# A hybrid decoder layer: the first stage (turn, norm, input projection, indexer) rebuilt

**Profile.** The page is one execution under the profiler, slowest core; times in us unless marked ns, Lnnn a source line. Parts: engine busy times, 40 slices in busy tenths (PEclk is TensorE's granted clock), DMA queues, the critical chain, the costliest instruction groups (busy, mean ns, idle before and its releaser), DMA issues.

```text
span 3104.7 us, 46438 instructions
## 1 busy us (share of the span) xinstructions
PE 2927.8 (94%) x18618; PEld 2682.9 (86%) x18618; DVE 1583.0 (51%) x2294; ACT 1028.8 (33%) x1315; POOL 210.5 (7%) x302
## 2 busy tenths in 40 slices
PE   5998999999999999999998997889999999979996
PEld 4666768888999999999998984788999999979995
DVE  1004106535787878787845341355555555553334
ACT  3101114433444444444444232333232323233332
POOL 0100301110111111111000000000000000000002
PEclk9999999989999999999999998899999999989998
DMA  4741635445555555555545557444555555535553
GB/s 147 145 115 55 183 122 180 160 156 170 145 142 150 136 149 137 150 136 151 137 132 160 136 214 250 145 128 143 149 149 149 149 149 149 144 103 151 151 151 101
DMA packets 691822, 455.44 MB, mean 147 GB/s; under 512 B 13342, under 2 KB 660990, under 8 KB 685566
## 3 DMA queue, kind: packets, MB, share of 16 engines
q1 hardware_dynamic: 679796, 414.59, 46.7%
q0 software_dynamic: 8944, 30.47, 3.8%
q10 hardware_dynamic: 3004, 9.30, 0.8%
HBM read 427.81 MB, written 26.51 MB: 146 GB/s over the span
## 4 chain that ended last, share of the span: by engine, by line
PE 91%; DVE 3%; DMA 2%; ACT 2%; issue 1%; POOL 0%; POOLq 0%; SPq 0%; ACTq 0%; DVEq 0%
PE psum L576 16%; PE psum L579 16%; PE psum L573 16%; PE psum L565 7%; PE psum L755 4%; PE psum L1098 3%; PE psum L1099 3%; PE psum L1100 3%; PE psum L909 2%; PE psum L760 2%; PE psum L647 1%; PE psum L887 1%; PE psum L1000 1%; PE psum L890 1%; PE psum L883 1%; DMA ring<-in_w_in 1%
## 5 line engine op out<-in xcount | busy, mean ns | idle before, releaser
L1240 DVE TENSOR_TENSOR w_low<-ring,w_high 128x2048 fp32r<-128x2048 f32 x262 | 606.6, 2316 | 371.2 <-ACT w_high L1740 371.1
L1740 ACT ACTIVATE w_high<-ring 128x2048 fp32r<-128x2048 f32 x264 | 504.1, 1911 | 615.7 <-PE psum L579 479.3
L576 PE MATMUL psum<-x_high,w_low 128*128 128x320 f32 x3328 | 525.6, 310 | 8.5 <-DVE w_low L1240 8.5
L573 PE MATMUL psum<-x_high,w_high 128*128 128x320 f32 x3328 | 528.6, 311 | 2.9 <-ACT w_high L1740 2.9
L576 PEld LDWEIGHTS psum<-x_high,w_low 128*128 128x128 f32 x3328 | 499.7, 189 | 9.1 <-DVE w_low L1240 9.0
L573 PEld LDWEIGHTS psum<-x_high,w_high 128*128 128x128 f32 x3328 | 495.9, 188 | 6.1 <-ACT w_high L1740 3.4
L579 PE MATMUL psum<-h_low,w_high 128*128 128x320 f32 x2880 | 451.7, 309 | 0.0
L579 PEld LDWEIGHTS psum<-h_low,w_high 128*128 128x128 f32 x2880 | 429.9, 188 | 0.0
L565 PE MATMUL psum<-h,ring 128*128 128x320 f32 x896 | 245.7, 437 | 7.5 <-DMA ring<-in_w_in 7.5
L565 PEld LDWEIGHTS psum<-h,ring 128*128 128x128 f32 x896 | 172.0, 192 | 80.5 <-issue 10.9
L1098 PE MATMUL psum<-y_high,w_down_high 128*128 128x320 f32 x704 | 219.5, 312 | 16.1 <-DVE w_low L1619 16.1
(11 more groups left out here) (380 smaller groups left out, 3390.0 us busy)
## 6 DMA issues: line engine op xcount, KB each, us to landing
ring<-in_w_in SPq DMA_DIRECT2D x128, 1024.0 KB, 5.5
ring<-in_w_up SPq DMA_DIRECT2D x88, 1024.0 KB, 5.6
ring<-in_w_down SPq DMA_DIRECT2D x64, 704.0 KB, 4.7
ring<-in_w_xk SPq DMA_DIRECT2D x16, 1024.0 KB, 5.1
ring<-in_w_xv SPq DMA_DIRECT2D x16, 1024.0 KB, 5.1
ring<-in_w_out SPq DMA_DIRECT2D x16, 1024.0 KB, 5.8
ring<-in_w_xq SPq DMA_DIRECT2D x16, 1024.0 KB, 5.8
ring<-in_w_xo SPq DMA_DIRECT2D x16, 1024.0 KB, 5.9
```

The costliest lines, as they stand in the source:

```text
L573: mm(out, w_hi[:, j % 2, k, :], x_hi[:, k, :], start=k == 0, stop=False)
L576: mm(out, w_lo[:, j, k, :], x_hi[:, k, :], start=False, stop=False)
L1240: V.tensor_tensor(w_lo[:, j], ring[:, j], w_hi[:, j % 2].bitcast(FP32), ALU.subtract).then_inc(N.slab_lo, 1)
L1740: F(w_hi[:, j % 2], ring[:, j], ACT.Copy).then_inc(N.slab_hi, 1)
```

**Old kernel.**

| what | before |
|---|---|
| median of 3 runs (lowest to highest) | 3107.33 us (3107.12 to 3107.55) |
| profiled execution: time, span | 3106.26 us, 3104.7 us |
| PE busy, share of span | 2927.8 us, 94% |
| DVE busy / ACT busy / POOL busy | 1583.0 / 1028.8 / 210.5 us |
| chain that ended last, by engine | PE 91%, DVE 3%, DMA 2%, ACT 2% |
| plain fp32 tiles (L565), matmul records, busy | 896, 245.7 us |
| DMA, mean over the span | 147 GB/s |

**Reference program.**

```python
def rms_norm(x, g):
    xf = x.astype(jnp.float32)
    y = xf * lax.rsqrt(jnp.mean(xf * xf, axis=-1, keepdims=True) + EPS)
    return (y * g.astype(jnp.float32)).astype(x.dtype)

def indexer_scores(iq, iw, ik):
    qk = jnp.einsum('bthd,bsd->bths', iq, ik, preferred_element_type=jnp.float32) * (IDX_DIM ** -0.5)
    return jnp.einsum('bths,bth->bts', jax.nn.relu(qk), iw.astype(jnp.float32))
...
    h = rms_norm(x, p['g_pre_mix'])
    z = jnp.einsum('btd,de->bte', h, p['w_in'])
    q, k, v, iq, iw, ik, hq, hf, hi, hg, ga, gb = jnp.split(z, splits, axis=-1)
...
    m = rms_norm(mem, g_mem)
    mk = jnp.einsum('bmd,de->bme', m, w_xk).reshape(B, M, X_HEADS, X_HEAD_DIM)
```

**Modification.** x is turned as its row blocks land (plain transposes, four chunks a bank). The root of the mean square is brought to all partitions by a product of ones with a diagonal matrix, and VectorE makes h from x, the gain and that row. Tiles 0 and 1 stay plain fp32; tiles 2 to 31 use three products with split slabs, and so do the index keys and weights (80 columns in one product). Values come out with channels on partitions and are turned by transposes. Memory turning, index scores, page scores and top-k stand between tiles. The rounded h is saved to DRAM (`xh_dram`) and read back ahead of the recurrent stage; its low part stays. The memory rows, most constants and part of the parameters are loaded later or from other queues. The score table `toep` and several buffers lie elsewhere.

```diff
             for j in range(R):
                 sp.dma_start(ring[:, j], w_in[:, :, O_IQ + j * P:O_IQ + (j + 1) * P]).then_inc(slab_ready[j], 16)
-            sp.wait_ge(N.row_T, 3 * KD)
-            sp.dma_start(w_ik[:, :, 0:80], w_in[:, :, O_IW:O_IW + 80]).then_inc(N.wik_loaded, 16)
-            sp.dma_start(w_ik[:, :, 80:144], w_in[:, :, O_IK:O_IK + 64]).then_inc(N.wik_loaded, 16)
+            sp.dma_start(w_ik[:, :, 0:64], w_in[:, :, O_IK:O_IK + 64]).then_inc(N.wik_loaded, 16)
+            sp.dma_start(w_ik[:, :, 64:80], w_in[:, :, O_IW:O_IW + 16]).then_inc(N.wik_loaded, 16)
+            sp.dma_start(consts[:, 2 * P:NCONST], const_dram[:, 2 * P:NCONST]).then_inc(N.const_loaded, 16)
...
+            def rows_T(m):
+                rows = TOK[m][1]
+                pe.wait_ge(rows_loaded[m], 16)
...
+                        last = tr(bank(2 + i % 6)[:, c * rows:(c + 1) * rows], x_rows[0:rows, m, f * P:(f + 1) * P],
+                                  ident[0:rows, 0:rows])
...
-            for f in range(KD):
...
-                    last = tr(bank(f % 2)[:, t0:t0 + rows], x_rows[0:rows, m, fc], ident[0:rows, 0:rows])
...
-                    last = mm(bank(2 + f % 2)[:, t0:t0 + rows], x_rows[0:rows, m, fc], diag[0:rows, m, 0:rows],
...
-                    last = mm(bank(4 + f % 2)[:, m * P:(m + 1) * P], m_rows[:, m, fc], diag[:, 3 + m, :],
...
+            for m, (t0, rows) in enumerate(TOK):
+                last = mm(bank(1)[:, t0:t0 + rows], ones[0:rows], diag[0:rows, m, 0:rows], start=True, stop=True)
...
+            for n in range(2):
+                pe.wait_ge(slab_ready[n], 16)
+                for k in range(KD):
+                    if n == 0:
+                        pe.wait_ge(N.h_ready, k + 1)
+                    last = mm(bank(n)[:, 0:T], ring[:, n, k, :], hT[:, k, :], start=k == 0, stop=k == KD - 1)
+                last.then_inc(N.slab_used, 1)
+
+            def tile(n):
+                pe.wait_ge(N.bank_free, n - 1)
+                pe.wait_ge(N.in_hi, IN_FIRST + 4)
+                three_products(n % R, n - B_SPLIT + 1, h_lo, N.in_lo, IN_FIRST + 4, chunks=n == 2).then_inc(N.slab_used, 1)
...
-            project(B_IQ, 8, hT)
...
-            project(B_K, 4, hT)
-            for j in range(R):
-                project_rows(16 * (B_V // R + 1), j, B_V + j + FREE - 1, hT, TOK)
...
-            project(B_QQ, 16, hT)
...
+            for n in range(2, B_K):
+                tile(n)
...
+            memory_T(range(4))
+            index_keys()
+            memory_T(range(4, 8))
+            for n in range(B_K, B_MEM):
+                tile(n)
+                if n == B_K:
+                    index_weights()
+                if B_V + 1 <= n <= B_V + KVH:
+                    values_T(n - B_V - 1)
+                if B_K + 1 <= n <= B_K + 8:
+                    index_scores(2 * (n - B_K - 1))
+                    index_scores(2 * (n - B_K - 1) + 1)
+                if n == B_QQ + 1:
+                    index_pages()
+                if n == B_QQ + 2:
+                    sample_scores(0)
+                    sample_scores(1)
+                if B_QQ + 3 <= n <= B_QQ + 8:
+                    sample_sum(n - B_QQ - 3)
+                    sample_scores(n - B_QQ - 1)
...
+            for f in range(KD):
+                dve.wait_ge(N.rows_act, f // 4 + 1)
+                V.scalar_tensor_tensor(hT[:, f], xT[:, f], G_PRE_MIX[:, f:f + 1], rstd, ALU.mult, ALU.mult)\
+                    .then_inc(N.h_ready, 1)
+            low(2)
+            low(3)
+            dve.wait_ge(N.h_ready, KD)
+            dve.wait_ge(N.slab_used, 2)
+            for q in range(4):
+                c = slice(4 * q, 4 * q + 4)
+                dve.wait_ge(N.in_hi, IN_FIRST + q + 1)
+                V.tensor_tensor(h_lo[:, c], hT[:, c], x_hi[:, c].bitcast(FP32), ALU.subtract).then_inc(N.in_lo, 1)
...
+            for n in range(8):
+                index_head(2 * n)
+                index_head(2 * n + 1)
+                low(B_K + 3 + n)
...
+            def tile(n, dst):
+                act.wait_ge(N.slab_used, n + 1)
+                slab_high((n + 2) % R, 16 * ((n + 2) // R + 1))
+                evacuate(n, dst)
...
+            evacuate(0, iqT[:, 0])
+            evacuate(1, iqT[:, 1])
+            act.dma_start(m_rows, mem_rows_of).then_inc(rows_loaded[3], 16)
+            act.wait_ge(N.x_evac, 8)
+            act.wait_ge(N.rows_act, 4)
+            act.dma_start(xt_dram, xT).then_inc(N.xT_saved, 16)
...
+            act.dma_start(xh_dram, x_hi.bitcast(FP32)).then_inc(N.xh_saved, 16)
...
+            def input_back(q):
+                act.dma_start(x_hi[:, 4 * q:4 * q + 4].bitcast(FP32), xh_dram[:, 4 * q:4 * q + 4]).then_inc(rows_loaded[q], 16)
...
-            pool.wait_ge(N.row_T, 3 * KD)
+            pool.wait_ge(N.xT_saved, 16)
+            G.memset(ikz, 0.0).then_inc(N.idx_zero, 1)
+            G.memset(iq_s, 0.0).then_inc(N.idx_zero, 1)
+            pool.wait_ge(N.m_T, 8)
             for i in range(DB * NPG):
```

More of the change, by code:

```diff
@@ L458, in _ @@
             for m, (_, rows) in enumerate(TOK):
-                sp.dma_start(x_rows[0:rows, m, :], x_rows_of[m]).then_inc(N.x_loaded, 16)
-            sp.dma_start(m_rows, mem_rows_of).then_inc(N.mem_loaded, 16)
+                sp.dma_start(x_rows[0:rows, m, :], x_rows_of[m]).then_inc(rows_loaded[m], 16)
+            for g, r0, src in parameter_rows(A)[8:]:
+                sp.dma_start(par_rows[r0:r0 + src.shape[0], g, :], src).then_inc(N.par_loaded, 16)
             def slab(s, j, src):
@@ L556, in _, with three_products @@
             mm, tr = nc.tensor.matmul, nc.tensor.transpose
-            def project(s0, tiles, rhs, n=T):
-                with pe.Fori(0, tiles // R) as it:
-                    for j in range(R):
[L562 to L568, removed]
+            def three_products(j, n, lo, split, count, b=None, chunks=False):
                 out = bank(j % 2 if b is None else b)[:, 0:T]
@@ L576, in three_products @@
                     mm(out, w_lo[:, j, k, :], x_hi[:, k, :], start=False, stop=False)
-                pe.wait_ge(split, count)
+                if not chunks:
+                    pe.wait_ge(split, count)
                 for k in range(KD):
+                    if chunks and k % 4 == 0:
+                        pe.wait_ge(split, count - 3 + k // 4)
                     last = mm(out, w_hi[:, j % 2, k, :], lo[:, k, :], start=False, stop=k == KD - 1)
@@ L638, in project_split @@
                         pe.wait_ge(N.bank_free, it * R + s0 + j + FREE - 1)
[L639 to L649, removed]
@@ L653, in _ @@
+            pe.wait_ge(N.ident_loaded, 16)
+            rows_T(0)
+            rows_T(1)
             pe.wait_ge(N.par_loaded, PAR_DMAS * 16)
             for g, rows in enumerate(PAR_ROWS):
[L655 to L658, removed]
@@ new lines, in index_keys, with index_weights @@
+            def index_keys():
+                pe.wait_ge(N.side_low, 1)
+                out = bank(2)[0:80, 0:T]
+                for w, x in ((w_ik_hi, x_hi), (w_ik_lo, x_hi), (w_ik_hi, h_lo)):
+                    for k in range(KD):
+                        last = mm(out, w[:, k, :], x[:, k, :], start=w is w_ik_hi and x is x_hi and k == 0,
+                                  stop=x is h_lo and k == KD - 1)
+                last.then_inc(N.ik_mm, 1)
+            def index_weights():
+                pe.wait_ge(N.ik_evac, 5)
+                pe.wait_ge(N.setup_evac, 2)
+                for m in range(2):
+                    tr(bank(7)[:, m * H:(m + 1) * H], iwT[0:H, m * P:(m + 1) * P], ident[0:H, 0:H])
+                mm(bank(7)[:, 64:64 + NS], const("heads_of", H), iwT[0:H, SEQ:T], start=True, stop=True)\
+                    .then_inc(N.setup_mm, 1)
@@ new lines, in index_scores, with values_T @@
+            def index_scores(n):
+                qt, j = n // 8, n % 8
+                pe.wait_ge(N.idx_zero, 2)
+                pe.wait_ge(N.m_evac, 8)
+                if n >= 5:
+                    pe.wait_ge(N.idx_free, n - 4)
+                kk = P * (qt + 1)
+                mm(bank(2 + n % 5)[:, 0:2 * kk], iqT[:, j, qt * P:(qt + 1) * P], ikz[:, :, 0:kk],
+                   start=True, stop=True).then_inc(N.idx_mm, 1)
+            def values_T(j):
+                pe.wait_ge(N.bank_free, B_V + j + 1)
+                if j:
+                    pe.wait_ge(N.v_evac, j)
+                else:
+                    pe.wait_ge(N.iw_evac, 2)
+                for m, (t0, rows) in enumerate(TOK):
+                    last = tr(bank(7)[0:rows, m * P:(m + 1) * P], vT[:, j, t0:t0 + rows], ident)
+                last.then_inc(N.v_T, 1)
@@ L719, in sample_scores, with index_pages @@
+            def index_pages():
+                pe.wait_ge(N.idx_free, 16)
+                pe.wait_ge(N.dup_ready, 1)
+                for i in range(4):
+                    for q in range(4):
```

(218 more changed lines are left out.)

344 lines of the change are left out of this document (146 added, 198 removed).

**After the run.** Change in run time: -4.7%.

The changed kernel takes 2962.35 us (median of 4 runs, 2959.19 to 2963.65) beside 3107.44 us of the kernel before on the same chip: the ratio is 0.9532, 95% interval 0.9515 to 0.9548. That is 145 us less.

What follows compares the result with a forecast made beforehand. TensorE was taken to set the pace up to the memory products: 26 + 228.5 + 45 = 299.5 us, with 12 us of stalls near 311, 140 us earlier; with some 5 us from the recurrent stage, 2962 us (8 in 10: 2932 to 2995).

Steps and rivals of the forecast that it cites:

- The first projection starts near 26 us: Front of the first stage: x turned as rows land, memory rows off the path to the root; first projection near 26 us.
- Thirty tiles at 7.04 us: Projection tiles of the first stage: 30 of three products at 7.04 us; with two plain ones at 8.63 us, 228.5 us.
- Side work between the tiles, 45 us: First stage: index and page work moved between tiles, without VectorE's chain, plus memory transposes and index keys, together 45 us.
- DMA stalls, 12 us: First-stage tiles: save of x, memory load, second save and bias table fall between tiles wanting slabs every 7 us; 12 us stalls.
- The strongest way to end slower, five holds of 33 us: First stage: slabs queue behind those transfers, five holds of 33 us cost 166 us, time about 3116 us; chance of slower 0.03.
- The recurrent stage wins 5 us: Recurrent stage: the split of h is read back instead of made anew, winning some 5 us.

**Why the prediction was right, and where its steps were not.**

The main cause of the 145 us: TensorE, which sets the end, has 117.8 us less to do in the first stage (397.0 us busy up to the memory stage before, 279.2 us after), and it stands 25.8 us less there. Three parts are shown by undoing each alone in the changed kernel: plain fp32 tiles and index keys cost 33.5 us more, h by products on TensorE 27.1 us more, the index work in one block 16.0 us more. That is 77 us, if one adds them. The other 68 us are read from the two traces alone. The root of the mean square is there 18 us earlier: its spreading starts at 17.0 us, and the turning behind the root started at 35.0 us. That turning took 58.3 us; besides 28.3 us of products for h it held some 30 us for x and the memory rows. What follows the root now takes 3.5 us, and the memory's transposes 3.3 us between the tiles, which is 23 us less. What is left, some 27 us, is the value tiles (10.97 us each while rows were written out, 8.6 us as plain columns), the index keys (17.4 us before, 8.6 us as one plain product of 80 columns), and a hold of 7.5 us by a slab in the kernel before with a lower clock behind it. No run undoes one of these alone.

The prediction said 2962 us (2932 to 2995), and 2962.35 was measured. That the total agrees to 0.4 us is luck, since errors cancelled: the memory stage starts at 308.0 us in place of 311, and the later stages give 1.5 us in place of 5.

- *The first projection starts near 26 us.* It started at 20.55 us, 5.5 us earlier; the 26 was an estimate with no row of the new front behind it. VectorE makes h at about the pace of the products, as said: the two plain tiles took 18.6 us instead of 17.3.
- *Thirty tiles at 7.04 us.* Right: the tiles in the first stage last as long as those of the recurrent stage did, and splitting, 2.3 us on VectorE and 1.9 us on ScalarE a tile, made PE wait in one place only, the last 2.4 us of the one hold, behind the late slab's landing. The Trainium skill, "FP8 and Floating Point Precision", section TensorE Precision Notes, says that true fp32 takes four passes through the array. The rows come near that: one product of a tile takes 2.35 us and the plain tile 8.62 us, 3.7 times as much, so three products win 1.58 us.
- *Side work between the tiles, 45 us.* It was about 40 us (308.0 - 20.55 - 18.6 - 211.2 - 15.2 for the hold - 2.5 at the end), and 2.6 us of that is a lower clock behind the hold.
- *DMA stalls, 12 us.* The size was near, one hold of 15.2 us, but the step behind it failed twice, so the size is luck too. The piece of 33.23 us in the chain of waits was read as a hold of PE. It is the flight of a slab, and the tiles that ran meanwhile are in it; the waits of the kernel before show how long PE really stood:

```profile
PE psum L565 <- DMA ring<-in_w_in: 7.5, 1, 7.5
```

  The same list has four long waits of PE ahead of the memory stage (23.8, 9.1, 9.0 and 7.5 us), where the prediction counted three. And the blame went to the save of x, a second save and small transfers, with the bias table as one of several. In the changed kernel the bias store is the cause: without it the kernel took 2945.88 us, 16.5 us less, the slabs landed in 5.7 us, and the hold was gone.

  The store was no slower before the change, 34.9 us there too. What the change moved is where the slab behind it falls. With the kernel before, the changed kernel, and the changed kernel with plain tiles, that slab was asked for 4.7, 1.5 and 6.2 us behind the store's issue, and landed 38 us behind it each time. PE had 25.8, 23.5 and 30.3 us of work meanwhile, so it stood 7.5, 15.2 and 1.6 us; the 15.2 include 2.4 us for the split and the copy. From 7.5 to 15.2 us only 2.3 us are work that became shorter; 3.1 us are the longer flight of a slab asked for sooner behind the store's issue, and the rest is that split and copy. In 125 to 150 us and 150 to 175 us of the changed kernel the granted clock was 0.86 and 0.80, between its two levels of 2.4 and 1.2 GHz on average, after PE had stood; without the store it was 1.00 in both. Sixteen matmuls behind the hold took 3.86 us, the same sixteen of the next tile 2.90.
- *The strongest way to end slower, five holds of 33 us.* It was built on the same misreading. One hold came, with one large store, and nothing like five.
- *The recurrent stage wins 5 us.* It did not. Its first product in the two kernels, first before, then after:

```profile
728.93 0.60 PE L593 MATMUL psum<-x_high,w_high 128*128 128x320 f32 x1 [6.42 <-ACT x_high L1875]
```

```profile
579.73 0.61 PE L597 MATMUL psum<-x_high,w_high 128*128 128x320 f32 x1 [5.77 <-DVE w_low L1196]
```

  The split of h is gone from there, and the wait is 0.65 us shorter: without it, the split of the first weight slab still ends at almost the same time. The memory stage up to this point took 271.7 us in place of 277.3, but most of that is not the change: TensorE's busy time for the same instructions fell from 269.6 to 264.8 us, at a granted clock of 0.96 in place of 0.94, and in the five variants of the changed kernel the stage took 274.9 to 276.6 us, at 0.94 or 0.95. What lies behind took 2379.9 us in place of 2375.8, and 2375.8 to 2379.4 us in those five. So of the 1.5 us by which the later stages became shorter, 0.65 are shown to be the change's, and the rest lies within what runs differ by. Why one run was granted more clock is not shown.

Making ScalarE copy a finished tile out before it splits the next slab left the time as it was (2962.73 us), though the wait is booked on that copy: the slab that is late belongs to the next tile, and the hold was 12.8 us in place of 15.2.

**What to carry to other kernels.**

Where one engine fills the time, count its work by rows and undo each part alone; here h and the index work gave back 27.1 and 16.0 us, near what the rows had said, and the tiles 33.5 us where the rows said 49, because a wait shrank with them. A piece of the chain of waits that names a DMA is that transfer's flight, so look in the list of waits for how long the engine stood. A large store sets the time at which the slab behind it lands, and the hold is what the engine's work until then does not cover: with the same store of 34.9 us, TensorE stood 7.5 us before the change and 15.2 us after it. So the store wants a place where no weight stream is needed, or to be made smaller; no run here tried either. And a difference of 5 us in a stage of two traces is worth a look at the granted clock, and at the same stage in other runs, before it is explained.

**What the runs showed of the hardware.**

One store of 3136 KB, 16 rows broadcast into 2048 rows of 392 floats, takes 34.9 us and keeps the 16 DMA engines at a busy share of 0.9 or more in nearly every slice, at about 105 GB/s, slabs included, while behind it they moved 290 GB/s at the same share. A 1 MB slab issued from SP beside it needed 36.3 us to land, and slabs 5.7 us (the middle one of six) without it, although GpSimd issued the store. The Trainium skill, "DMA: Bandwidth & Descriptors", section Issuing engines are not separate DMA queues, says that transfers run on the same 16 engines and interleave whoever issues them; the trace agrees, by these two numbers. Unexpected was how much one store takes while it is under way: in all, only about a third of the 290 GB/s was moved. Which part of the store's shape makes it slow, no run here shows.
